# Output projection: 128-wide sample operand, seven block sums for it, and the last column pair as a plain product

### What is the reference?

```python
def merge_and_norm(x, attn, za, c, zc, gt, ln_conv_g, ln_conv_b, w_att_out, w_conv_out, w_o, ln_post_g, ln_post_b):
    a_br = (attn * jax.nn.silu(za)) @ w_att_out
    c_br = (jax.nn.silu(layer_norm(c, ln_conv_g, ln_conv_b)) * jax.nn.silu(zc)) @ w_conv_out
    gate = jax.nn.sigmoid(gt.astype(jnp.float32)).astype(x.dtype)
    mixed = gate[..., 0, :] * a_br + gate[..., 1, :] * c_br
    return layer_norm(DEEPNORM_ALPHA * x + mixed @ w_o, ln_post_g, ln_post_b)   # w_o: 2048 x 2048
```

### Which lines change?

- Samples: each sample product takes the 128-wide operand (high and low tokens side by side) with both the high and the low part of the weights.
- B12 is no operand any more in pairs 0 to 2. T3 becomes B12 - B22, and the samples take B11, B21, T3 and B22; with B22 goes a new token operand, the sum of both contraction halves.
- The last pair is a plain product of B11, B12, B21, B22, 128 rows at a time; its operands are kept, its samples go with the first rows, and a row is added to `y` by one 512-wide operation. The rows are finished in the order 0, samples, 1, 2, 3.
- The operand B11 of pair 0 is made one branch tile earlier.
- The early loads of the branch weights (`load_early`) start one tile later.

```diff
-FIRST_ORDER = ("B11", "B12", "T3", "T1", "T2", "B21", "B22", "T4")
-LATER_ORDER = ("B11", "B12", "T1", "T2", "B21", "B22", "T3", "T4")
+FIRST_ORDER = ("B11", "T3", "T1", "T2", "B21", "B22", "T4")
+LATER_ORDER = ("B11", "T1", "T3", "T2", "B21", "B22", "T4")
+LAST_ORDER = ("B11", "B12", "B21", "B22")
+ROW_BANKS = (4, 5, 7, 0)
...
-        Y_ORDER = (0, 2, 4, 1, 3)
+        Y_ORDER = (0, 4, 1, 2, 3)
...
-                if 0 <= n - EARLY_FROM - 1 < KC:
-                    load_early(n - EARLY_FROM - 1)
+                if 0 <= n - EARLY_FROM - 2 < KC:
+                    load_early(n - EARLY_FROM - 2)
...
-                    pool.wait_ge(op_lo, half_of(q, "B12", h) + 1)
-                    pool.wait_ge(wo_here[q % 2][SLOT["B22"]], quarter_landed(q))
                     pool.wait_ge(op_sum, op_sum_at(q, "T1", h))
-                    sum_of("T3", h, "B22", "B12")
+                    sum_of("T3", h, "B12", "B22")
...
+                if j == KC - 2:
+                    act.wait_ge(weight_scale_ready, 2)
+                    for h in range(2):
+                        op_high(0, "B11", h)
...
-                if j == KC - 1:
-                    for name in FIRST_ORDER[0:2]:
-                        for h in range(2):
-                            op_low(0, name, h)
...
+                if j == KC - 2:
+                    for h in range(2):
+                        op_low(0, "B11", h)
...
             end = WP - 1
             for i, t in enumerate(Y_ORDER):
                 r = YROWS[t]
-                if t == 1:
-                    dve.wait_ge(row_out, 5)
-                    make_u(end, 1)
-                    add_u(end, 0, 1, 1)
-                    add_product(end, "P1", 0, 0, 1)
-                    add_product(end, "P2", 0, 0, 1)
-                    add_product(end, "P5", 0, 1, 1)
-                    add_product(end, "P3", 0, 1, 1)
-                if t == 3:
-                    add_u(end, 1, 0, 1)
-                    add_u(end, 1, 1, 1)
-                    add_product(end, "P5", 1, 1, 1)
-                    dve.wait_ge(row_out, 6)
-                    add_product(end, "P7", 1, 0, 1)
-                    add_product(end, "P7", 1, 1, 1)
-                    dve.wait_ge(row_out, 7)
-                    add_product(end, "P4", 1, 0, 1)
+                dve.wait_ge(row_out, i + 1)
+                cols = slice(2 * WB * end, 2 * WB * end + 2 * WB)
+                if t == 4:
+                    add_samples(end)
+                else:
+                    add_up(y[:, t, cols], ps[:, ROW_BANKS[t], :], y[:, t, cols])
                 row_stats(end, t)
...
-            def sample_product(name, op, h):
-
-                row, col = divmod(SLOT[name], 2)
-                cols = slice(WB * col, WB * col + WB)
+            def sample_product(k0, x, col, op, h, starts, stops):
+
+                out = ps[:, 6, WB * col:WB * col + WB]
                 for c in range(WK // 2):
-                    k = WK * row + h * WK // 2 + c
-                    ends = name == "B22" and h == 1 and c == WK // 2 - 1
-                    starts = name == "B11" and h == 0 and c == 0
-                    both = (ps[:, 6, cols], tok[:, k, A_SAMPLE:A_SAMPLE + 128], op[:, 0, c, :])
-                    high = (ps[0:64, 6, cols], tok[:, k, A_SAMPLE:A_SAMPLE + 64], op[:, 1, c, :])
-                    mm(*(high if ends else both), start=starts, stop=False)
-                    ins = mm(*(both if ends else high), start=False, stop=ends)
+                    k = k0 + h * WK // 2 + c
+                    for b in range(2):
+                        ins = mm(out, tok[:, k, x:x + P], op[:, b, c, :],
+                                 start=(starts and c == 0 and b == 0), stop=(stops and c == WK // 2 - 1 and b == 1))
                 return ins
...
-            for name in ("B11", "T1", "T2", "B21", "B22", "T3", "T4"):
-                pe.wait_ge(out_step, EVICTED[WP - 1][FREED_BY[PRODUCT[name]]])
-                for h in range(2):
-                    ins = product(name, kept_ops[name][h], h, 1, BANKS[WP - 1][PRODUCT[name]], True, True)
+            def row_product(t, name, h):
+
+                row, col = divmod(SLOT[name], 2)
+                return product(*plain_tokens(t, row), kept_ops[name][h], h, 0,
+                               ps[:, ROW_BANKS[t], col * WB:(col + 1) * WB],
+                               name == "B11" and h == 0, name == "B22" and h == 1)
+
+            for t in range(4):
+                pe.wait_ge(out_step, bank_freed(WP - 1, ROW_BANKS[t]))
+                for name in LAST_ORDER:
+                    for h in range(2):
+                        if t == 0:
+                            pe.wait_ge(op_lo, half_of(WP - 1, name, h) + 1)
+                        ins = row_product(t, name, h)
+                        if t == 0:
+                            if name == "B11" and h == 0:
+                                pe.wait_ge(out_step, EVICTED[WP - 2]["B22"])
+                            last = sample_product(*plain_sample[name], kept_ops[name][h], h,
+                                                  name == "B11" and h == 0, name == "B22" and h == 1)
                 ins.then_inc(row_out, 1)
+                if t == 0:
+                    last.then_inc(row_out, 1)
```

More of the change, by code:

```diff
@@ L168, in pair_order @@
 def pair_order(q):
-    return FIRST_ORDER if q == 0 else LATER_ORDER
+    return FIRST_ORDER if q == 0 else LATER_ORDER if q < WP - 1 else LAST_ORDER
 def half_of(q, name, h):
-    return 16 * q + 2 * pair_order(q).index(name) + h
+    return 14 * q + 2 * pair_order(q).index(name) + h
 def op_sum_at(q, name, h=1):
@@ L184, in quarter_landed @@
     return 16 * (q // 2 + 2 + (3 if q % 2 == 0 else 0))
-EVICTS = dict(B11=0, B12=0, T1=2, T2=4, B21=2, B22=5, T3=2, T4=1)
-FREED_BY = dict(P1="B21", P2="B21", P3="B22", P4="T4", P5="T1", P6="T2", P7="T3")
+EVICTS = dict(B11=1, T1=0, T3=2, T2=5, B21=1, B22=3, T4=1)
+FREED_BY = dict(P1="T2", P2="B21", P3="B22", P4="T4", P5="T2", P6="T2", P7="T3")
 def product_banks():
-    return [dict(zip([PRODUCT[name] for name in pair_order(q) if name in PRODUCT], (4, 5, 7, 0, 1, 2, 3)))
-            for q in range(WP)]
+    return [dict(zip([PRODUCT[name] for name in pair_order(q)], (4, 5, 7, 0, 1, 2, 3))) for q in range(WP - 1)]
 def evicted_after():
     total, out = 0, []
-    for q in range(WP):
+    for q in range(WP - 1):
         own = {}
@@ L206, in evicted_after, with bank_freed @@
     return out
[L209 to L215, removed]
+def bank_freed(q, bank):
+    return max(EVICTED[q - 1][FREED_BY[kind]] for kind, other in BANKS[q - 1].items() if other == bank)
 EVICTED = evicted_after()
@@ L260, in build @@
     half_ops = [at(f"half_op{o}", [P, 2, WK // 2, WB], F16, op_ring[o]) for o in range(4)]
-    kept_at = dict(B11=0, B12=W0 + 3 * BL, T1=BL, T2=2 * BL, B21=3 * BL, B22=W0 + 5 * BL, T3=W0 + 3 * BL, T4=W0 + 4 * BL)
+    kept_at = dict(B11=BL, B12=3 * BL, B21=0, B22=2 * BL)
     kept_ops = {name: [at(f"kept_{name}{h}", [P, 2, WK // 2, WB], F16, kept_at[name] + h * BL // 2) for h in range(2)]
-                for name in LATER_ORDER}
+                for name in LAST_ORDER}
     post_g = at("post_g", [P, D], F32, W0)
@@ L328, in build @@
     A_SAMPLE = A_TWO + 4 * 2 * P
+    A_BOTH = 4 * 2 * P
+    A_DOWN = 2 * 2 * P
     M0 = B0 + 2 * XB
@@ L348, in build @@
     sums_tmp = at("sums_tmp", [P, 3, 2 * P], F32, M0 + 3488)
+    sample_tmp = at("sample_tmp", [P, 64], F32, M0 + 3488 + 3072)
     u_tmp = at("u_tmp", [P, 2, WB], F32, M0 + 3488)
@@ L888, in _ @@
                     load_quarter(q, slot)
-            sp.wait_ge(op_sum, op_sum_at(3, "T4"))
-            sp.wait_ge(op_lo, half_of(3, "T3", 1) + 1)
+            sp.wait_ge(op_lo, half_of(WP - 1, "B12", 1) + 1)
             for v, dst in ((ln_post_g, post_g), (ln_post_b, post_b)):
@@ L1038, in sum_of @@
                     nc.gpsimd.tensor_tensor(out, a, b, ALU.subtract).then_inc(op_sum, 1)
+                pool.wait_ge(wo_here[q % 2][SLOT["B12"]], quarter_landed(q))
                 for h in range(2):
                     pool.wait_ge(op_lo, half_of(q, "B11", h) + 1)
-                    pool.wait_ge(wo_here[q % 2][SLOT["B12"]], quarter_landed(q))
                     sum_of("T1", h, "B12", "B11")
+                pool.wait_ge(wo_here[q % 2][SLOT["B22"]], quarter_landed(q))
                 for h in range(2):
-                    pool.wait_ge(op_lo, half_of(q, "B12", h) + 1)
-                    pool.wait_ge(wo_here[q % 2][SLOT["B22"]], quarter_landed(q))
                     pool.wait_ge(op_sum, op_sum_at(q, "T1", h))
-                    sum_of("T3", h, "B22", "B12")
+                    sum_of("T3", h, "B12", "B22")
                 for h in range(2):
@@ L1485, in mix_high, with op_high @@
                 act.wait_ge(mix_lo, 2 * WK + 3 * (j - WK) + 1)
-                nc.scalar.activation(tok[:, j, 0:2 * P], sums_tmp[:, 2, :], ACT.Copy, scale=mix_scale
```

(153 more changed lines are left out.)

19 lines of the change are left out of this document (4 added, 15 removed).

### What did one profiled run look like?

The page is one execution under the profiler, slowest core; times in us unless marked ns, Lnnn a source line. Parts: engine busy times, 40 slices in busy tenths (PEclk is TensorE's granted clock), DMA queues, the critical chain, the costliest instruction groups (busy, mean ns, idle before and its releaser), DMA issues.

```text
span 1552.9 us, 30374 instructions
## 1 busy us (share of the span) xinstructions
PE 1496.0 (96%) x11726; PEld 1156.9 (74%) x11726; DVE 841.6 (54%) x1632; ACT 970.6 (63%) x1310; POOL 674.9 (43%) x614
## 2 busy tenths in 40 slices
PE   9999999999999999999898899999999999999984
PEld 9955677887777777777666677877777777677763
DVE  4343677834231011078767788584233346697888
ACT  5797765766565565566666766779757665633430
POOL 5254433433233343554544465775433334454350
PEclk9999999999999999999999999999999999999997
DMA  7344242333235556554566533333488782533013
GB/s 260 82 109 117 72 112 77 98 111 97 78 84 164 152 146 192 145 136 129 143 162 157 142 106 86 92 90 108 129 259 247 224 264 81 195 109 110 1 55 122
DMA packets 300559, 203.65 MB, mean 131 GB/s; under 512 B 11153, under 2 KB 285041, under 8 KB 299583
## 3 DMA queue, kind: packets, MB, share of 16 engines
q1 hardware_dynamic: 295271, 191.37, 43.3%
q10 hardware_dynamic: 5160, 10.48, 1.8%
HBM read 185.67 MB, written 16.87 MB: 130 GB/s over the span
## 4 chain that ended last, share of the span: by engine, by line
PE 75%; DMA 8%; ACT 7%; DVE 6%; issue 1%; POOL 1%; SPq 1%; DVEq 0%; ACTq 0%
PE ps L2145 47%; PE ps L2523 9%; DMA raw<-in_w_in_dram 8%; PE ps L2545 7%; PE ps L2217 3%; ACT squares L1081 2%; ACT squares L1388 1%; PE ps L2561 1%; DVE y L1998 1%; PE ps L2283 1%; PE ps L2412 1%; PE ps L2560 1%; PE ps L2402 1%; SPq L813 1%; POOL wlo L945 1%
## 5 line engine op out<-in xcount | busy, mean ns | idle before, releaser
L2145 PE MATMUL ps<-x,whi 128*128 128x288 f16 (+2 forms) x4864 | 927.0, 291 | 0.0
L2145 PE MATMUL ps<-x,wlo 128*128 128x288 f16 (+2 forms) x2432 | 707.1, 291 | 0.0
L2145 PEld LDWEIGHTS ps<-x,whi 128*128 128x128 f16 x4864 | 472.0, 98 | 148.6 <-issue 8.4
L945 POOL TENSOR_TENSOR wlo<-scaled,whi 128x1024 f16<-128x1024 f32 x192 | 410.6, 2160 | 361.6 <-ACT whi L1103 361.6
L2145 PEld LDWEIGHTS ps<-x,wlo 128*128 128x128 f16 x2432 | 238.1, 98 | 71.5
L1102 ACT ACTIVATE scaled<-raw,few 128x1024 f32<-128x1024 f32 x160 | 183.4, 1146 | 16.6 <-POOL few L956 7.6
L1081 ACT ACTIVATE squares<-raw 128x2048 bf16<-128x2048 f32 x79 | 150.2, 1902 | 64.5 <-DMA raw<-in_w_in_dram 64.5
L2523 PE MATMUL ps<-b,whi 128*128 128x288 f16 x1024 | 188.4, 286 | 0.5 <-POOL wlo L945 0.5
L1103 ACT ACTIVATE whi<-raw,few 128x1024 f16<-128x1024 f32 x160 | 182.4, 1140 | 0.0
L1847 DVE SCALAR_TENSOR_TENSOR ps<-U,dwT,ps 128x512 f32<-128x512 f32 x232 | 175.2, 755 | 0.0
L1088 ACT ACTIVATE few<-ps 128x1 f32<-128x1 f32 x80 | 13.3, 166 | 242.1 <-PE ps L2156 231.7
(11 more groups left out here) (341 smaller groups left out, 1723.0 us busy)
## 6 DMA issues: line engine op xcount, KB each, us to landing
raw<-in_w_in_dram SPq DMA_DIRECT2D x82, 1024.0 KB, 5.6
wo_raw<-in_w_o_dram SPq DMA_DIRECT2D x28, 1024.0 KB, 11.5
both_gates<-gates_dram SPq DMA_DIRECT2D x16, 576.0 KB, 6.9
early_w<-in_w_att_out_dram SPq DMA_DIRECT2D x16, 512.0 KB, 4.3
early_w<-in_w_conv_out_dram SPq DMA_DIRECT2D x16, 512.0 KB, 5.7
raw<-in_w_att_out_dram SPq DMA_DIRECT2D x16, 512.0 KB, 5.0
raw<-in_w_conv_out_dram SPq DMA_DIRECT2D x16, 512.0 KB, 6.3
gates_dram<-tmp_gate ACTq DMA_DIRECT2D x24, 288.0 KB, 2.1
```

What stands on the lines that cost most here:

```text
L945: ins = nc.gpsimd.tensor_tensor(wlo16[:, buf, c], scaled[:, c], whi16[:, buf, c], ALU.subtract)
L2145: ins = mm(ps[:, bank + half, 0:width], w[b][:, k, :], x16[:, k, x, t0 + half * width:t0 + (half + 1) * width], start=(k == 0 and m == 0), ...
```

### How long did it take before?

| what | value |
|---|---|
| median of 3 runs | 1554.21 us (1553.21 to 1559.59) |
| profiled execution: time / span | 1554.67 us / 1552.9 us |
| TensorE matmul (PE) busy | 1496.0 us, 96% of the span |
| VectorE / ScalarE / GpSimd busy | 841.6 / 970.6 / 674.9 us |
| chain that ended last, by engine | PE 75%, DMA 8%, ACT 7%, DVE 6% |
| stretch 1320 to 1500 us: PE / DVE / POOL busy | 170.7 / 143.7 / 86.3 us of 180 |
| stretch 1500 to 1540: PE / DVE busy | 30.6 / 38.0 us of 40 |
| stretch 1540 to 1553: PE / DVE busy | 0.0 / 9.9 us of 13 |

### What was expected?

The prediction took TensorE to set the time from 1315.0 us on, in the output projection, then a tail of VectorE work and stores. It summed -28 + 5 - 12 - 3 to about -38 to -42 us: 1514 us, range 1504 to 1529.

### Did it help?

The edit saved 3.3% of the run time.

The changed kernel takes 1503.52 us (median; 1503.18 to 1503.58), against 1554.35 us of the kernel before in the same comparison: ratio 0.9666, 95% interval 0.9644 to 0.9688.

The account below looks back on a forecast made before the run.

Parts of the forecast that it names:

- The loads moved by a tile and the extra token operands run beside matmuls: nothing.: Early branch-weight loads one tile later and added token operands: both hidden beside matmuls, so no change in time.
- Samples, -28 us, "all on the path": Output projection: with one operand shape, eight sample matmuls take 0.88 us instead of 1.76; 28 us less, all on the path.
- Gaps "at about 8 to 10 us": TensorE's idle gaps in the output projection: about 12 us before, left at about 8 to 10; -3 in the sum.
- Last pair, +5 us: Last pair of the projection: 384 matmuls in the plain form instead of 336, 5 us more.
- tail, -12 us: From TensorE's end to the span's end: about 10 us instead of 22.3, 12 us less.
- The way to slower, GpSimd's sums exposed at 5.9 us each.: Projection: twelve GpSimd sums no longer hidden, 5.9 us each, 71 us, ending near 1583 us; slower given chance 0.01.

### Why was the prediction right in direction and 10 us short?

The kernel became 51 us faster (1554.35 to 1503.52 us); the forecast was 1514 us, 1504 to 1529. The main causes, in microseconds: the load queue that no longer stands still (25: with the early loads one tile later, and nothing else changed, the kernel took 1529.9 us), the samples at one operand shape (about 20 net), and the shorter tail (12), less the larger plain product of the last pair (5).

- **"The loads moved by a tile and the extra token operands run beside matmuls: nothing."** This step failed: a term of 24 us was put at nothing. With the early loads one tile later and nothing else changed the kernel went from 1555.92 to 1529.9 us. The loads do run beside matmuls, but they shared a queue with the weight loads, and in that queue stood a wait for ScalarE's squares of an early tile, which ScalarE makes only after squaring the weight tile just loaded. So the next weight tile could not be asked for before the last one had landed and both squares were made: 14.9 us a round, against about 12 us of matmuls. TensorE paid 21.5 us in 13 short waits between 650 and 900 us, and some more at a granted clock of 0.97 between 750 and 800 us. That it was the wait and not the bytes or the order of the loads is shown by a run with a third buffer for the early weights, where the loads kept their place and order: 1528.97 us. The page of before had told it: ScalarE stood idle for 64.5 us in front of its squares of `raw`, waiting for a DMA, and 8% of the chain that ended last was that DMA. I read the profile where the large edit acts and not where the one-line edit acts. The extra token operands were not free either, as far as the traces tell: with the early loads alone the projection began at 1288.57 us, in the changed kernel at 1291.41, and TensorE's waits for the low half of the branch weights grew from 0.5 to 2.9 us.
- **Samples, -28 us, "all on the path".** The size was right: 0.22 us to 0.11 us a matmul, 1.76 to 0.87 us for a half block, 256 such matmuls. "All on the path" was wrong: with the samples alone put back to the two shapes the changed kernel took 1523.14 us, only 19.5 us more, mostly because waits of 15.5 us shrank to 10.4 us beside them and the matmuls behind these waits ran faster. In that run a matmul came 0.21 to 0.23 us behind one of the other width and 0.12 to 0.13 us behind one of the same width, 64 or 128. The Trainium skill, "TensorEngine Tiling (Array Packing)", Key Properties, says that a change of tiling mode drains TensorE. The trace agrees in the price of a change; no row here shows the drain itself.
- **Gaps "at about 8 to 10 us", down from 12.** They grew. TensorE's matmuls need 203.2 us of the 215.7 us before and 180.1 of the 200.1 us after, so what is not matmul pace went from 12.5 to 20.0 us: 7.5 us more where I had 3 less. One wait, for T3 of the first pair, is 10.67 us; before, the sample products of B12 (3.5 us) and the slower samples of B11 stood there. I had seen that less hides T3, and put no number to it. In the changed kernel T3's conversion stands behind the whole gating of branch tile 15 on ScalarE and VectorE; with it moved ahead the kernel took 1497.9 us. VectorE was late there for one more reason: its gating of tile 14, which comes first, was stretched by some 8 us while GpSimd made its sums (last section).
- **Last pair, +5 us, and tail, -12 us.** Both hold in the trace. From TensorE's end to the end of the span it was 22.3 us and is 9.9 us (about 10 forecast), and VectorE now waits 3.5 us for the last row instead of holding it up. Neither was run alone, so that these two sizes are from the traces only.
- **The way to slower, GpSimd's sums exposed at 5.9 us each.** It did not come about in that form: TensorE waited for T3 in pairs 0 and 1 (10.67 and 4.80 us) and for no operand after that, and of ScalarE's 73.7 idle us in front of the conversions 56.0 went by in waiting for TensorE and 13.7 for a sum. But GpSimd's sums were not free: while they ran, VectorE's conversions of T1 and T3 in pair 1 took 9.9 us for four, against 5.0 at the pace of two conversions without GpSimd (2.48 us), and the wait of 4.80 us ended with one of them, a conversion of T3 that took 3.45 us instead of 1.24.

The sum with measured terms: -28 + 5 - 12 + 7.5 - 23.6 = -51 us. The forecast's terms make -38. Two of them were wrong in opposite directions, the loads and token operands by -23.6 and the gaps by +10.5 us, so that the time came out so near the range is luck.

### What carries over to other kernels?

Read every line of a diff against the stretch where that line acts: a one-line move of a load can be worth as much as a rewritten product, and the place to see it is what the engine that consumes the other loads of that queue was waiting for. A wait for a free buffer holds up everything behind it in its queue; here one more buffer, or asking one step later, removed it. When work on the critical engine gets shorter, look for what it had been hiding at that very place, and move the hidden step ahead along with it. When side work of one engine is started earlier, look at what the others do at that moment: it may slow them.

### What did the runs show of the hardware that was not expected?

VectorE's operations with two inputs in SBUF each lasted about as long as a subtraction on GpSimd while GpSimd was subtracting. GpSimd's sums and VectorE's gating of branch tile 14 in the changed kernel, then the same lines for tile 15 without GpSimd at work, and last the conversions that begin with T3 (timeline, start, us):

```profile
1284.38 10.88 POOL L1036 TENSOR_TENSOR wo_raw<-wo_raw,wo_raw 128x1024 f32<-128x1024 f32 x4 [4.91 <-DVE half_op L1923]
```

```profile
1285.35 2.91 DVE L1985 SCALAR_TENSOR_TENSOR both_gates<-both_gates,few 128x576 f32<-128x576 f32 x1
1288.29 2.26 DVE L1935 TENSOR_TENSOR sample_tmp<-both_gates 128x64 f32<-128x64 f32 x1
...
1301.63 0.82 DVE L1985 SCALAR_TENSOR_TENSOR both_gates<-both_gates,few 128x576 f32<-128x576 f32 x1 [0.16 <-DVE both_gates L1978]
1302.49 0.22 DVE L1935 TENSOR_TENSOR sample_tmp<-both_gates 128x64 f32<-128x64 f32 x1
...
1307.89 4.87 DVE L1923 SCALAR_TENSOR_TENSOR half_op<-wo_raw,small,half_op 128x1024 f16<-128x1024 f32 x4
```

A 64-wide addition took 2.26 us instead of 0.22, and a 576-wide operation 2.91 instead of 0.82: about 2 us more each, whatever the size, as if each had waited for most of one of GpSimd's four subtractions (2.7 us). An operation with one SBUF input was not slowed: the statistics of a row took 0.70 us on average from 1358.42 us on, beside GpSimd, and 0.69 us at the end of the kernel without it. The Trainium skill, "SBUF — State Buffer", Who interferes with whom, says that a VectorE instruction with two SBUF inputs contends with a GpSimd instruction that reads SBUF. The trace agrees, with the numbers above.

So making B11 one tile earlier, which let GpSimd start its sums during the gating of tile 14, stretched that gating by some 8 us (four operations, about 2 us each); in the kernel before, the same 576-wide operation of tile 14 took 0.82 us. VectorE then had no pause above 1.3 us until it converted T3 from 1307.89 us on, though GpSimd's four sums were through at 1295.3 us. An estimate from these rows: up to 8 of the 10.67 us for which TensorE waited for T3 go back to this. No run held GpSimd back there, so what it cost in the end is open.
